# Expert 0's weights loaded during the mixer, routing on the un-normed turned x, and a later memset in the gating stage

## What was changed

The six slots for expert weights (`front`) and the router's tables are allocated ahead of the mixer's block. Slots 0 to 2 lie where the mixer's w_part and x_part lie; slots 3 to 5 hold the mixer's qkT, soft, positive and rope. The mixer's SyncE loads the tables and expert 0 at its end. The expert stage becomes one block: the router multiplies the transposed x, with the gain put into w_router by GpSimd and the norm's factor put onto the logits; the first gather goes part by part; item 0 is written out ahead of the loop, and the end of the list, the gates and the split of the bias stand within it. The sums are added to x bank by bank. In the gating stage the loads of three rows of tables go behind the third column's load, and the memset goes ahead of GpSimd's low parts of the fifth column.

```diff
+UPS, DOWNS, SLOT = 4, 2, 4096
+UP_SLOT, DOWN_SLOT = (5, 4, 0, 1), (2, 3)
@@ mixer_stage
+    with ExitStack() as under:
+        w_part = [under.enter_context(... "m_w_{n}", [P, KC, BANK], F32R)) ...]
+        x_part = [under.enter_context(... "m_x_{n}", [P, KC, T], F32R)) ...]
+    c.open_experts()
-        qkT = sb("qkT", [P, 4, PAIRS, T])
+        qkT = c.slot(3).rearrange("p (a i t) -> p a i t", a=4, i=PAIRS)
+        soft, positive = (c.slot(i)[:, 0:HEADS * DIAG]... for i in (4, 5))
+        weight = scored
@@ sync
+                c.load_expert_tables(sp)
+                sp.wait_ge(soft_done, PAIRS)
+                sp.wait_ge(roped, 2)
+                c.load_up(sp, 0, 0)
+                sp.wait_ge(arg_done, PAIRS)
+                c.load_up(sp, 0, 1)
+                sp.wait_ge(w_used, SEGS * KC)
+                c.load_up(sp, 0, 2)
+                c.load_up(sp, 0, 3)
+                c.load_down(sp, 0, 0)
+                sp.wait_ge(s_done, PAIRS)
+                c.load_down(sp, 0, 1)
@@ expert_stage, sync
+                item(1, 1)
+                items = count(sp)
+                with sp.Fori(2, items) as i:
+                    item(i, listed_at(sp, i + EXPERT_AT, E - 1))
@@ gpsimd
+                pool.wait_ge(c.router_in, 32)
+                nc.gpsimd.tensor_tensor(c.w_router[:, :, :], c.w_router[:, :, :],
+                                        c.col("g_ffn", 0, KC).unsqueeze(2).to_broadcast([P, KC, E]),
+                                        ALU.mult).then_inc(router_gained, 1)
@@ tensor: gather
+                    for a in range(3):
+                        for tc in range(TC):
+                            if first:
+                                pe.wait_ge((first_part, second_part, third_part)[a], tc + 1)
+                            for k in range(KC):
+                                ins = nc.tensor.matmul(...)
@@ tensor: item
+                        if first and k == 3:
+                            finish_list()
+                        if first and k == 5:
+                            turn_gates()
...
-                    pe.wait_ge(bias_split, 1)
+                    pe.wait_ge(bias_split, 3)
...
+                    if first:
+                        open_sums()
@@ tensor: start
+                for k in range(KC):
+                    for tc in range(TC):
+                        ins = nc.tensor.transpose(c.banks[:, TURN_X + k // 2, ...], c.x[:, tc, ...], c.ident[:, :])
+                    if k % 2:
+                        ins.then_inc(turned, 1)
+                pe.wait_ge(router_gained, 1)
+                for k in range(KC):
+                    pe.wait_ge(by_act, k // 2 + 1)
+                    for tc in range(TC):
+                        ins = nc.tensor.matmul(c.banks[:, LOGIT, ...], c.xT[:, k, ...], c.w_router[:, k, :], ...)
+                ins.then_inc(routed, 1)
...
+                gather(0, True)
...
+                item(0, True)
+                items = count(pe)
+                with pe.Fori(1, items) as i:
+                    item(i, False)
@@ scalar
+                for b in range(KC // 2):
+                    act.wait_ge(turned, b + 1)
+                    nc.scalar.activation(c.xT[...], c.banks[:, TURN_X + b, :], ACT.Copy).then_inc(by_act, 1)
+                act.wait_ge(root_done, 1)
+                for tc in range(TC):
+                    nc.scalar.activation(by_k(parts[:, 0, :, :], tc), rows(c.x, tc), ACT.Copy,
+                                         scale=rstd[:, tc:tc + 1]).then_inc(first_part, 1)
+                for tc in range(TC):
+                    act.wait_ge(rest_done, tc + 1)
+                    nc.scalar.activation(parts[:, 1, tc, :], rest[:, tc, :], ACT.Copy).then_inc(second_part, 1)
...
+                for i in range(3):
+                    if i:
+                        act.wait_ge(bias_rest, i)
+                    at = slice(0, (3 - i) * E)
+                    nc.scalar.activation(bias_part[at, :], bias[at, :], ACT.Copy).then_inc(bias_split, 1)
@@ vector
+                    ins = v.scalar_tensor_tensor(logits[:, tc, :], c.banks[:, LOGIT, ...], rstd[:, tc:tc + 1],
+                                                 c.b_router[:, :], ALU.mult, ALU.add)
...
+                v.nop().then_inc(marked, 1)
+                v.nop().then_inc(negated, 1)
+                rest_of(0)
+                rest_of(1)
+                dve.wait_ge(ranked, 1)
...
+                pick_item(0, 0)
+                dve.wait_ge(ranked, 2)
...
+                last_part(0)
+                last_part(1)
+                choose_item(0)
+                dve.wait_ge(gathered, 1)
+                take_gathered()
+                rest_of_bias(0)
...
+                item(0, 0, 0, (1, 0), True)
...
+                        dve.wait_ge(summed, 2 * tc + h + 1)
@@ gating_stage, sync
                     if j == 1:
                         sp.dma_start(b_v[:, :], ...)
+                    if j == 2:
                         sp.dma_start(ln_g[:, :], ...)
                         sp.dma_start(ln_b[:, :], ...)
                         sp.dma_start(w_sT[:, :, :]..., d["w_sT"]).then_inc(ws_in, 16)
@@ gating_stage, gpsimd
                 for j in range(2 * NB):
-                    if j == 1:
+                    if j == NB:
                         pool.wait_ge(ws_in, 16)
                         pool.drain()
                         nc.gpsimd.memset(w_sT[P // 2:P, :, 0:P // 2], 0.0).then_inc(masked, 1)
```

More of the change, by code:

```diff
@@ L106, in dve_rstd, with open_experts, sb, sem @@
             chain(dve, v.scalar_tensor_tensor(y if step < 2 else var, t, 1.5, y, ALU.add, ALU.mult))
+    def open_experts(self):
+        self.experts = es = ExitStack()
+        def sb(name, shape, dt=F32):
+            return es.enter_context(self.nc.sbuf_tensor(name, shape, dt))
+        def sem(name):
+            self.expert_semaphores.append(self.nc.alloc_semaphore(name))
+            return self.expert_semaphores[-1]
+        self.expert_semaphores = []
+        self.front = sb("front", [P, FRONT * SLOT])
+        self.w_router = sb("w_router_sb", [P, KC, EXPERTS])
+        self.b_router = sb("b_router_sb", [P, EXPERTS])
+        self.upto = sb("upto", [P, P])
+        self.number = sb("number", [P, BLOCKS * 2 * CAP])
+        self.expert_no = sb("expert_no", [P, EXPERTS])
+        self.extra_col = sb("extra_col", [P, 3])
+        self.work_list = sb("work_list", [1, LIST], I32)
+        self.y = sb("e_y", [P, BANK])
+        self.router_in, self.r_const_in, self.list_in, self.b_down_in = (sem(n) for n in (
+            "router_in", "r_const_in", "list_in", "b_down_in"))
+        self.up_in = [sem(f"up_in{q}") for q in range(UPS)]
+        self.down_in = [sem(f"down_in{h}") for h in range(DOWNS)]
@@ new lines, in slot, with load_up, load_down, load_expert_tables @@
+    def slot(self, i):
+        return self.front[:, i * SLOT:(i + 1) * SLOT]
+    def load_up(self, sp, e, q):
+        sp.dma_start(self.slot(UP_SLOT[q]), self.dram["w_up"][bass.ds(e * P, P), q * SLOT:(q + 1) * SLOT]).then_inc(
+            self.up_in[q], 16)
+    def load_down(self, sp, e, h):
+        sp.dma_start(self.slot(DOWN_SLOT[h]), self.dram["w_down"][bass.ds(e * (2 * P) + h * P, P), :]).then_inc(
+            self.down_in[h], 16)
+    def load_expert_tables(self, sp):
+        d = self.dram
+        sp.dma_start(self.w_router[:, :, :], d["w_router"].rearrange("(k p) n -> p k n", p=P)).then_inc(
+            self.router_in, 16)
+        sp.dma_start(self.b_router[:, :], rows_to_all(self.row("b_router"))).then_inc(self.router_in, 16)
+        for tile, name in ((self.upto, "upto"), (self.number, "number"), (self.expert_no, "expert_no"),
+                           (self.extra_col, "extra_col")):
+            sp.dma_start(tile[:, :], d[name]).then_inc(self.r_const_in, 16)
+        for h in range(2):
+            sp.dma_start(self.y[CAP * h:CAP * h + EXPERTS, :], d["b_down"][:, h * BANK:(h + 1) * BANK]).then_inc(
+                self.b_down_in, 16)
+        sp.dma_start(self.work_list[:, :], d["work_list"]).then_inc(self.list_in, 16)
@@ L295, in mixer_stage @@
         squares = sb("squares", [P, TC, HW])
-        qkT = sb("qkT", [P, 4, PAIRS, T])
+        qkT = c.slot(3).rearrange("p (a i t) -> p a i t", a=4, i=PAIRS)
         decay = sb("decay", [P, HEADS, DIAG])
[L298 to L301, removed]
+        soft, positive = (c.slot(i)[:, 0:HEADS * DIAG].rearrange("p (h n) -> p h n", h=HEADS) for i in (4, 5))
+        rope = [c.slot(4 + i // 2)[:, HEADS * DIAG + i % 2 * BANK:HEADS * DIAG + (i % 2 + 1) * BANK].rearrange(
+            "p (c h d) -> p c h d", c=TC, h=HEADS) for i in range(4)]
         ssum = sb("ssum", [P, TC, HEADS])
@@ L940, in expert_stage @@
         spot = sb("spot", [E3, MAX_EXTRA])
[L942 to L957, removed]
         bias = sb("bias", [3 * E, 2 * D])
+        chooser = sb("chooser", [3 * E, E])
@@ L1152, in _, with item @@
             def _(sp):
-                items = count(sp)
```

(183 more changed lines are left out.)

276 lines of the change are left out of this document (92 added, 184 removed).

## The computation

```python
x = x + concat([y_a, y_b]) @ w_out              # end of the mixer
hn = rmsnorm(x, g_ffn_norm)
logits = hn @ w_router + b_router               # 32 experts
top_vals, top_idx = top_k(logits, 4)
gates = softmax(top_vals)
# for each expert e, for its tokens xb:
hgu = xb @ w_up_gate[e] + b_up_gate[e]          # 1024 x 2048
h = min(glu, 7) * sigmoid(1.702 * min(glu, 7)) * (clip(lin, -7, 7) + 1)
y = h @ w_down[e] + b_down[e]                   # 1024 x 1024
x = x + sum over experts of gate * y
...
v = layernorm(v, ln_g, ln_b)                    # gating stage
w_s = w_s * mask                                # 16 groups of 128 x 128
y = u * (einsum(w_s, v) + b_s)
```

## The kernel as it stood

| | |
|---|---|
| time, median of 3 (lowest to highest) | 2046.19 us (2046.1 to 2048.6) |
| profiled execution: its time, its span | 2043.59 us, 2041.9 us |
| PE busy | 1800.7 us (88%) |
| VectorE busy | 776.9 us (38%) |
| ScalarE busy | 519.6 us (25%) |
| GpSimd busy | 214.3 us (10%) |
| mean granted TensorE clock | 0.958 |
| read from HBM | 551.15 MB, 271 GB/s over the span |

### One profiled run, no edit

One profiled execution on the slowest core, in us unless ns is written; L12 is line 12 of the kernel. 1 busy time (PEld: TensorE's weight loads), 2 busy tenths in 40 slices (PEclk: granted clock), 3 DMA queues, 4 the chain that ended last, 5 costly groups with the idle time before them and its releaser, 6 DMA issues. The chain is left out here.

```text
span 2041.9 us, 28928 instructions
## 1 busy us (share of the span) xinstructions
PE 1800.7 (88%) x11506; PEld 1111.6 (54%) x11506; DVE 776.9 (38%) x1364; ACT 519.6 (25%) x804; POOL 214.3 (10%) x149
## 2 busy tenths in 40 slices
PE   7886699988898898989888889988998999888997
PEld 6664333333333333333333367977997776847996
DVE  7923411111101111111111273945554656445555
ACT  4521111111111011101110145434542303214452
POOL 4420400000000000000000034430000104200000
PEclk9998799999999999999999999998998999888998
DMA  7313799999999999999999645437432432117530
GB/s 262 135 42 119 326 421 428 428 428 428 427 428 428 428 428 428 428 427 428 428 428 428 288 192 206 171 95 291 179 150 55 156 104 72 55 41 289 192 137 31
DMA packets 104399, 554.11 MB, mean 271 GB/s; under 512 B 17377, under 2 KB 27618, under 8 KB 78898
## 3 DMA queue, kind: packets, MB, share of 16 engines
q1 hardware_dynamic: 104338, 553.26, 67.1%
HBM read 551.15 MB, written 2.10 MB: 271 GB/s over the span
## 5 line engine op out<-in xcount | busy, mean ns | idle before, releaser
L1214 PE MATMUL banks<-ring,xsT 128*64 128x512 f32 x2048 | 457.7, 597 | 42.0 <-DMA ring<-in_w_up 41.1
L1214 PEld LDWEIGHTS banks<-ring,xsT 128*64 128x64 f32 x2048 | 143.1, 137 | 350.6 <-issue 266.4
L1313 DVE TENSOR_SCALAR glu<-banks 128x512 f32<-128x512 f32 x32 | 22.1, 691 | 663.1 <-PE banks L1221 663.1
L1250 PE MATMUL banks<-ring,hT 128*64 128x512 f32 x1024 | 230.2, 603 | 22.0 <-ACT hT L1269 22.0
L1250 PEld LDWEIGHTS banks<-ring,hT 128*64 128x64 f32 x1024 | 71.5, 138 | 158.6 <-issue 130.5
L1903 PE MATMUL banks<-f_xT_hi,f_w_hi 128*128 128x256 f32 x512 | 146.8, 287 | 5.6 <-DVE f_w_lo L1988 5.6
L1903 PE MATMUL banks<-f_xT_hi,f_w_lo 128*128 128x256 f32 x512 | 146.7, 286 | 0.0
L1903 PE MATMUL banks<-f_xT_lo,f_w_hi 128*128 128x256 f32 x512 | 146.6, 286 | 0.0
L1265 ACT ACTIVATE sig<-glu 128x512 f32<-128x512 f32 x32 | 20.1, 630 | 478.3 <-DVE glu L1313 478.3
L267 PE MATMUL banks<-w_arena 128*128 128x256 f32 (+1 forms) x400 | 120.2, 462 | 5.9 <-ACT w_arena L2694 3.6
L1360 POOL TENSOR_TENSOR p_w_lo<-p_w_raw,p_w_hi 128x1024 fp32r<-128x1024 f32 x4 | 12.4, 3112 | 929.8 <-ACT p_w_hi L1404 929.7
(11 more groups left out here) (411 smaller groups left out, 2765.5 us busy)
## 6 DMA issues: line engine op xcount, KB each, us to landing
ring<-in_w_up SPq DMA_DIRECT2D x128, 2048.0 KB, 24.8
ring<-in_w_down SPq DMA_DIRECT2D x64, 2048.0 KB, 20.4
ring<-in_ffn_w SPq DMA_DIRECT2D x30, 2048.0 KB, 7.9
m_raw<-in_w_in SPq DMA_DIRECT2D x7, 2048.0 KB, 8.6
ring<-in_sgu_in SPq DMA_DIRECT2D x7, 2048.0 KB, 8.7
w_arena<-in_w_rkv SPq DMA_DIRECT2D x6, 2048.0 KB, 13.0
ring<-in_sgu_out SPq DMA_DIRECT2D x4, 2048.0 KB, 7.5
m_raw<-in_w_out SPq DMA_DIRECT2D x2, 2048.0 KB, 8.0
```

Of the source, the lines that this page charges most:

```text
L1214: ins = nc.tensor.matmul(c.banks[CAP * h:CAP * (h + 1), bank, :], xsT[:, k, :], up_slot[k // 2][:, o:o + BANK], start=k == 0, stop=False)
L1250: ins = nc.tensor.matmul(c.banks[CAP * h:CAP * (h + 1), DOWN, :], hT[:, at:at + CAP], down_slot[half][:, o:o + BANK], start=k == 0, stop=k ...
L1313: v.tensor_scalar(glu[:, :], c.banks[:, GLU, :], LIMIT, None, ALU.min).then_inc(glu_ready, 1)
```

## Measured

The kernel now needs 1.3% less time.

| | before | after |
|---|---|---|
| time, median of 4 (lowest to highest) | 2047.37 us (2046.1 to 2048.6) | 2020.93 us (2018.26 to 2022.8) |
| profiled execution: its time, its span | 2043.59, 2041.9 us | 2018.26, 2016.5 us |
| ScalarE, GpSimd busy | 519.6, 214.3 us | 485.7, 191.1 us |

The ratio is 0.9868, 95% interval 0.9854 to 0.9881: 26.4 us less by the medians. The two profiled executions differ by 25.3 us; that of the kernel before is shorter than any of its timed ones. In the profile of the kernel before 17 of the 40 slices read 421 GB/s or more, not 15.

What follows compares the result with a forecast made beforehand. The expert loop was taken as DMA-bound; 24.5 + 1 + 7 = 32.5 us, 2046.2 - 32.5 = 2013.7 us. The range, its limits not given, covers a first item held up to 8 us and a gating wait that only moves.

Steps and rivals of the forecast that it cites:

- The loop is bound by the DMA, so only the date of the first release counts: Expert loop: DMA share 1.01 at 428 GB/s, so its end follows the release of expert 0's first slot.
- loading expert 0 early: End of the mixer: expert 0's weights are loaded there, so these loads leave the path; one expert is 29.4 us.
- the queue is empty before the first release: Expert stage's start: before the release of expert 0's first slot the DMA queue stands empty, share 0.01.
- the end of the router's matmuls: Expert stage's router: matmuls follow plain transposes instead of the norm and end at 191.5 us, against 199.4 before.
- The 11 us from routed to first matmul: Expert stage's start: 11 us estimated from routed to the first expert matmul, so item 0 starts near 202.5 us.
- the split's remainders: Between routed and the first expert matmul: remainders of the split, about 4 of the 11 us.
- pick, gather and copy: Between routed and the first expert matmul: picking, gathering and copying, about 4 of the 11 us.
- The forecast's gain of 24.5 us: Expert stage: first release near 207 us, 24.5 us gained and kept whole by the DMA-bound loop.
- The sums added bank by bank: End of the expert loop: adding the sums bank by bank gives about 1 us.
- The term that came out smaller: gating: Gating stage: moving the memset removes PE's 8.3 us wait for POOL; moved row loads give little; 7 us counted.

## Looking back

### Why the prediction was right, and where it was not

The main cause of the measured 26.4 us is the shorter routing (the work from the stage's start to the first expert matmul): it lets that matmul start 26.4 us earlier, in front of a loop that runs at the DMA's pace. That the two figures are the same is chance. By the length of the expert stage it brings 17.1 us alone and 23.3 with the prefetch (expert 0's weights loaded during the mixer), which alone brings none. The gating stage adds 3 to 7 us.

- **The direction and the size.** 2013.7 us were forecast, a gain of 32.5; 2020.93 us were measured, a gain of 26.4 us (ratio 0.9868, 0.9854 to 0.9881). Between the two profiled executions the gain is 25.3. Of the some 7 us that it lacks, 3.5 are in the gating stage, some 3, net, in stages with unchanged code, and under 1 in all that lies ahead of them.
- **The main cause.** "The loop is bound by the DMA, so only the date of the first release counts" held for this kernel, where the queue is empty when the release comes. The DMA share is 0.92 in the 30 us behind the first reload and 1.00 to 1.01 from there to the last load, in both kernels. The first reload is issued 25.7 us earlier (206.18 for 231.91 us), where 24.5 were forecast. The next stage starts 24.7 us earlier; 23.3 of these lie in the expert stage. It does not hold as a rule: with the new routing and expert 0's loads back in the stage, the first reload came 23.6 us after the stage's start (23.8 with the prefetch), and yet the stage was 6.2 us longer, because the queue was full with expert 0 by then.
- **Which part brings it.** The forecast lumped the prefetch and the routing together: it said that loading expert 0 early takes these loads off the path, and that the queue is empty before the first release. In the kernel before they weren't on the path, and the queue was empty only at the end: its share was 0.94 from 190 to 225 us, with expert 0's loads, and 0.01 from 225 to 230. Runs told the two parts apart by the length of the expert stage: 978.7 us before, 979.2 with the prefetch alone, 961.6 with the new routing alone, 955.4 with both. The prefetch alone is worth nothing: before, expert 0's weights had landed by about 223 us, and the first matmul was released by VectorE's xsT at 226.06 us. That left 3 us, so a much shorter routing would have met those loads. The routing alone is worth 17.1 us; expert 1's reloads then stand behind expert 0's own loads in the queue. The last 6.2 us come only with both.
- **The routing's steps.** The forecast put the end of the router's matmuls at 191.5 us and the first expert matmul at 202.5; they came at 188.1 (184.40 + 3.73) and 199.6. The stage's start was 1.3 us earlier; the rest of the first step is the turn, which overlaps the router's matmuls. The 11 us from routed to first matmul measured 11.5, with 4.1 for the split's remainders and 4.1 for pick, gather and copy, where some 4 each were put. Of the 26.4 us gained by then, 14.6 are there when the logits are taken: the router's matmuls start 11.3 us earlier (184.40 for 195.68), and VectorE takes the logits 0.2 us behind them where it took 3.5. The other 11.8 lie between the logits and the first expert matmul. How they divide among broadcast hits, the later list and gates, and the gather by parts was not run.
- **Luck in the date of the release.** The forecast let the first release (206.18 us; 207 forecast) follow 4.5 us behind the first expert matmul, though the rows of before had 5.9 there; it took 6.6. The first expert matmul came 2.9 us sooner than forecast, and took 2.1 us longer to its release than forecast, so the two misses mostly cancel. The forecast's gain of 24.5 us is itself between what its own two dates give, 23.6 and 24.9.
- **From the matmul to the end of the stage 2.6 us were lost on the way,** 0.9 of it given back. 0.7 us went by the first reload: item 0's first matmuls still run with a granted clock of 0.54 between 199 and 206 us, the lower of the two levels (1.2 GHz) for most of it, after PE had waited 3.0 and 2.7 us for the hits and the pick. The same matmuls ran at the lower level before too, but for 4.2 us (from 226.06), now for 5.9 (from 199.61). Another 0.8 went in item 0, which holds the end of the list, the gates and the opening of the sums: 29.44 us between its first reload and the next item's, 28.69 before. 1.1 us went along the 883 us of the loop, not traced further. The sums added bank by bank gave back 0.9, forecast as 1.
- **The term that came out smaller: gating.** The prediction took 7 us for PE's wait of 8.3 us for the late memset. That wait did go, but in the profiled execution the stage has only become 3.5 us shorter (167.27 to 163.76), and with the gating change alone the kernel took 5.1 us less (2.9 to 7.4, an interval that still holds 7). What the prediction left out is shown all the same: with the memset gone GpSimd subtracts at the same time that VectorE computes its root on 128x2 values. Four of the root's eleven operations took 1.19 to 1.28 us for 0.16, the chain 6.4 us for 2.1, and PE waited 4.0 us for the low parts queued behind it. With GpSimd held until the root was done they took 0.16 us again and the 4.0 us wait went; a wait of 2.0 us for GpSimd came in its place. By the Trainium skill, "SBUF — State Buffer", section "Who interferes with whom", VectorE and GpSimd share one pair of ports under an exclusive lock, and when VectorE is in a 2-port mode, whoever issues first has the pair for the whole instruction. That GpSimd made them long is shown by the run with it held; that the port is how, no run here separates, but the trace agrees with the rule: each long operation lasts about as long as one of GpSimd's subtractions (5.01 us for four).
- **What else is missing in the gating stage is TensorE's clock.** The same code took 163.8 us in two profiled executions and 160.4 and 161.0 in two others, while PE's waits for the low parts don't tell them apart: 5.8 and 5.6 us in the long ones, 5.6 and 4.3 in the short ones. In the long ones the granted clock was 0.89 in the 15 us about the wait for VectorE (1.00 in the short ones), and it dipped again 72 us later. The later window that holds the same work, first in the kernel after (stage 163.8 us) and then in the one with expert 0's loads put back (160.4 us):

```profile
1265.00:1280.00 15.00, 13.11 (x99) 12.90 (x99) 13.28 (x16) 9.06 (x18) 6.64 (x4) 0.91 0.62 229
```

```profile
1275.00:1290.00 15.00, 13.11 (x110) 12.90 (x109) 13.58 (x15) 9.38 (x19) 6.66 (x4) 1.00 0.65 236
```

  99 matmuls against 110 in as long a stretch. Before, this part had no dip; and in the short executions the stage is 6.3 to 6.9 us shorter than before. That is near the forecast's 7, but by two misses that nearly cancel: the new wait takes some 4 us, and the old one had cost more than its 8.3 us, as the matmuls behind it ran at a granted clock of 0.52, the lower level. This window of before spans the end of that wait at 1229:

```profile
1223.00:1233.00 10.00, 3.97 (x9) 3.17 (x10) 1.58 (x3) 2.53 (x6) 5.93 (x5) 0.52 0.77 295
```

  So some 3 us that the change frees are given back in executions that dip; that the clock is the whole of these 3 us is argued from the windows and not shown by a run. Whether the change makes dips likelier isn't known.
- **The remainder is in code that nobody changed.** The RWKV stage took 257.7 us before and 261.3 after; PE's wait there for a tile that comes back from DRAM was 2.7 us before and 7.3 after. In a kernel that differs from before in the gating stage alone the stage took 261.0 us with a wait of 5.2, so 3.3 of the 3.6 us came without the new expert stage. The three profiled executions with the new expert stage had waits of 6.1 to 7.3. Whether something of it belongs to the change stays open. The mixer's end, 1.4 us earlier after, is no gain that can be shown either: the expert stage began at 182.8, 186.3 and 187.8 us in three other executions with that mixer, with expert 0's loads or without. The expert stage itself is steady: 978.7, 979.0 and 979.2 us in three kernels with the old routing, 955.2 and 955.4 in two with the new routing and the prefetch.

### What to carry to other kernels

In a loop that keeps the DMA full, find the first reload after the cold start. If the queue is empty when it comes, the end moves with it nearly one for one (25.7 us gave 24.7 here), and shortening the work ahead of it pays. A prefetch of the first weights pays only when that work is already shorter than their loads. Look at the whole stretch ahead of the first release before calling the queue empty. When a wait for GpSimd is taken away, look at what VectorE does in that time, above all at chains of tiny dependent operations, before counting the whole wait as gain. For a term of a few microseconds, compare stage lengths in several profiled executions, as unchanged stages moved by 1.5 to 3.6 us here.

### What the runs showed of the hardware

A VectorE operation on 128x2 values, 0.16 us alone, took 1.2 us beside GpSimd's subtractions of 128x512 fp32 values (5.01 us for four), up to four times in a row: its price was that of GpSimd's instruction, not of its own size. A transfer out of a stage isn't worth its length: 12.6 MB, 29.4 us at 428 GB/s, moved out of the expert stage gave 0 us with the old routing and 6.2 us with the new one.
